# Forgetting attention of a two-model kernel: the decay bias as an extra row of zero-padded queries and keys instead of a separate matmul

**Profile.** How to read it: one execution, slowest core, us unless ns; L and a number is a source line. 1 busy time by engine, 2 the same in 40 slices (tenths; PEclk the granted TensorE clock), 3 DMA queues, 4 the chain that set the end, 5 groups by cost and what they waited for, 6 DMA issues and landing times.

```text
span 1400.4 us, 27560 instructions
## 1 busy us (share of the span) xinstructions
PE 1333.7 (95%) x10230; PEld 1286.6 (92%) x10230; DVE 912.4 (65%) x1513; ACT 806.5 (58%) x1567; POOL 79.6 (6%) x80
## 2 busy tenths in 40 slices
PE   6999999998999999999999899799999899989997
PEld 6999999998999999999999887699999899977887
DVE  5777536866777536777536666577764575566764
ACT  6666534446666536666535554666664443456773
POOL 2000001012000001000001000220000000000000
PEclk9999999999999999999999999899999899999999
DMA  5766653653766643767543332356675253345441
GB/s 198 241 229 240 227 189 111 196 169 108 248 228 237 224 157 102 240 225 246 204 150 113 106 102 72 121 180 235 228 263 176 90 153 118 102 156 167 131 126 46
DMA packets 63441, 240.00 MB, mean 171 GB/s; under 512 B 7120, under 2 KB 8576, under 8 KB 63232
## 3 DMA queue, kind: packets, MB, share of 16 engines
q1 hardware_dynamic: 63168, 238.84, 51.6%
q0 software_dynamic: 192, 0.04, 0.0%
HBM read 237.76 MB, written 1.05 MB: 171 GB/s over the span
## 4 chain that ended last, share of the span: by engine, by line
PE 76%; DVE 11%; ACT 7%; issue 3%; DMA 1%; DVEq 0%; ACTq 0%; SPq 0%
PE bank L1738 19%; PE bank L1740 19%; PE bank L1739 19%; DVE w_lo L1050 5%; PE bank L1745 3%; ACT w_hi L585 2%; ACT ada_raw L661 2%; PE bank L1746 2%; PE bank L1810 2%; PE bank L1811 1%; PE bank L1803 1%; DMA ada_raw<-ada_w 1%; PE bank L2105 1%; DVE ada_raw L1138 1%; DVE arena L1151 1%
## 5 line engine op out<-in xcount | busy, mean ns | idle before, releaser
L1050 DVE TENSOR_TENSOR w_lo<-raw,w_hi 128x1024 fp32r<-128x1024 f32 (+1 forms) x376 | 492.9, 1315 | 336.4 <-ACT w_hi L585 336.1
L1738 PE MATMUL bank<-x_hl,w_hi 128*128 128x272 f32 (+1 forms) x1776 | 516.4, 291 | 14.2 <-DVE w_lo L1050 14.0
L1740 PE MATMUL bank<-x_hl,w_lo 128*128 128x272 f32 (+1 forms) x1776 | 510.9, 288 | 0.0
L1739 PE MATMUL bank<-x_hl,w_hi 128*128 128x272 f32 (+1 forms) x1776 | 509.2, 287 | 0.0
L585 ACT ACTIVATE w_hi<-raw 128x1024 fp32r<-128x1024 f32 (+1 forms) x376 | 413.9, 1107 | 130.6 <-PE bank L1740 109.8
L1738 PEld LDWEIGHTS bank<-x_hl,w_hi 128*128 128x128 f32 x1776 | 335.7, 189 | 17.2 <-ACT arena L621 8.4
L1739 PEld LDWEIGHTS bank<-x_hl,w_hi 128*128 128x128 f32 x1776 | 338.3, 190 | 0.6
L1740 PEld LDWEIGHTS bank<-x_hl,w_lo 128*128 128x128 f32 x1776 | 335.3, 189 | 0.0
L1738 PE MATMUL bank<-a_hi,w_hi 128*128 128x272 f32 (+1 forms) x960 | 278.2, 290 | 14.6 <-DVE w_lo L1050 3.9
L1740 PE MATMUL bank<-a_hi,w_lo 128*128 128x272 f32 (+1 forms) x960 | 274.6, 286 | 0.0
L1739 PE MATMUL bank<-a_lo,w_hi 128*128 128x272 f32 (+1 forms) x960 | 274.1, 286 | 0.0
(11 more groups left out here) (276 smaller groups left out, 1407.5 us busy)
## 6 DMA issues: line engine op xcount, KB each, us to landing
raw<-w SPq DMA_DIRECT2D x312, 512.0 KB, 4.5
raw<-w SPq DMA_DIRECT2D x64, 704.0 KB, 4.6
ada_raw<-ada_w SPq DMA_DIRECT2D x48, 512.0 KB, 3.6
h<-x_in SPq DMA_DIRECT2D x1, 1088.0 KB, 5.0
work<-bands SPq DMA_DIRECT2D x1, 544.0 KB, 7.1
cst<-consts SPq DMA_DIRECT2D x1, 528.0 KB, 4.7
out<-h SPq DMA_DIRECT2D x1, 512.0 KB, 3.0
out<-h SPq DMA_DIRECT2D x4, 128.0 KB, 2.3
```

What stands on the lines that cost most here:

```text
L1050: ve.tensor_tensor(w_lo[:, s, 0:n], raw[:, s, 0:n], w_hi[:, s, 0:n].bitcast(F32), ALU.subtract).then_inc(w_lo_ready, 1)
L1738: te.matmul(dst, w_hi[:, s, a:a + P], rhs_hi, start=first, stop=False)
L1739: te.matmul(dst, w_hi[:, s, a:a + P], rhs_lo, start=False, stop=False)
L1740: return te.matmul(dst, w_lo[:, s, a:a + P], rhs_hi, start=False, stop=last)
```

**Starting point.**

| | before |
|---|---|
| median of 3 runs | 1402.21 us |
| profiled execution: time, span of the core | 1402.24 us, 1400.4 us |
| mean granted TensorE clock | 0.984 |
| TensorE busy | 1333.7 us (95%) |
| VectorE busy | 912.4 us (65%) |
| ScalarE busy | 806.5 us (58%) |
| GpSimd busy | 79.6 us (6%) |
| chain that ended last | TensorE 76%, VectorE 11%, ScalarE 7% |

**Computes.**

```python
def odd_mixer(h, w_in, b_f, qnorm_g, knorm_g, w_out):
    proj = (h @ w_in).astype(jnp.float32)
    q, k, v, g, fl = jnp.split(proj, [FOX_WIDTH, 2 * FOX_WIDTH, 3 * FOX_WIDTH, 4 * FOX_WIDTH], axis=-1)
    hd = lambda t: t.reshape(b_, s_, FOX_HEADS, FOX_HEAD_DIM)
    q = rms_norm_2(hd(q), qnorm_g).transpose(0, 2, 1, 3)
    k = rms_norm_2(hd(k), knorm_g).transpose(0, 2, 1, 3)
    v = hd(v).transpose(0, 2, 1, 3)
    logf = jax.nn.log_sigmoid(fl + b_f.astype(jnp.float32))
    cumf = jnp.cumsum(logf, axis=1).transpose(0, 2, 1)
    for blk in range(s_ // FOX_BLOCK):          # 2 blocks of 128 queries
        logits = (jnp.einsum('bhqd,bhkd->bhqk', q[:, :, q0:q1], k[:, :, :q1]) * scale
                  + cumf[:, :, q0:q1, None] - cumf[:, :, None, :q1])
        probs = jax.nn.softmax(jnp.where(mask, logits, -jnp.inf), axis=-1)
        outs.append(jnp.einsum('bhqk,bhkd->bhqd', probs, v[:, :, :q1]))
    o = jnp.concatenate(outs, axis=2).transpose(0, 2, 1, 3).reshape(b_, s_, FOX_WIDTH)
    o = o * jax.nn.silu(g)
    return o.astype(h.dtype) @ w_out
```

**Change tried.** The queries of a pair go into a tile with one plane for each head, in which the other head's 64 partitions are zero except for one row of ones. The keys of all pairs have a tile of the same form, in which that one row holds the negated cumulated forget gate; GpSimd clears it once, and two DMAs write the rows. The scores of a head are then two float32 matmuls over all 128 partitions, without the bias matmul. Further, the heads' matmuls are ordered head by head instead of alternating, and VectorE splits the next weights and makes the low part of pair p-3 ahead of the softmax of pair p-2.

```diff
--- before.py
+++ after.py
@@ -186,7 +186,7 @@
 
         work = sb("work", [P, 4, T])
 
-        q_n = sb("q_n", [P, SEQ])
+        q_half = sb("q_half", [P, 2, T])
         vn = sb("vn", [P, 3, P])
         small = sb("small", [P, 32])
 
@@ -199,16 +199,11 @@
         HG_CHUNKS = (4, 5, 6, 7, 0, 1, 2, 3)
 
         PAIRS, GATES = 8, 8
-        k_n = arena[:, 0:SEQ]
-        BIAS = P + SEQ
-        bias_rows = arena[:, SEQ:SEQ + PAIRS * BIAS // 2].bitcast(BF16).rearrange("p (j n) -> p j n", j=PAIRS)
+        k_all = arena[:, 0:16 * SEQ].rearrange("p (j e t) -> p j e t", j=PAIRS, e=2)
         gates = arena[:, 16 * SEQ:24 * SEQ]
         fox_in = [arena[:, (24 + i) * SEQ:(25 + i) * SEQ] for i in range(6)]
         probs2 = arena[:, 30 * SEQ:33 * SEQ].rearrange("p (e k) -> p e k", e=2)
         ident_c, causal_c = (arena[:, 33 * SEQ + i * 64:33 * SEQ + i * 64 + 64].bitcast(BF16) for i in range(2))
-        ones_b = arena[:, 33 * SEQ + 128:33 * SEQ + 192].bitcast(BF16)
-        bias_parts = ada_raw[:, :, :].rearrange("p a b -> p (a b)")[0:16, 256:256 + 3 * BIAS // 2].bitcast(BF16).rearrange(
-            "p (k n) -> p k n", k=3)
         probs_t = ada_raw[:, :, :].rearrange("p a b -> p (a b)")[:, 0:6 * P].rearrange("p (e k) -> p e k", e=2)
 
         def fox_bank(u):
@@ -260,7 +255,7 @@
         def names(pairs):
             return [a + str(c) for a, c in pairs]
 
-        pool.phase("setup", ["ones", "eps6", "eps5", "one"])
+        pool.phase("setup", ["ones", "eps6", "eps5", "one", "q_half", "one0", "one1"])
         vec.phase("setup", ["lam", "half0", "half1", "half2", "half3", "subg", "gq", "lbm", "lb0", "lb1", "lb2",
                             "lbs", "lbt", "lbr", "lbq", "lbn", "lamd", "laml"])
         act.phase("setup", ["cond", "lame", "lbe"])
@@ -418,6 +413,7 @@
         vec.phase("hg", HG_VEC)
         pe.phase("hg", ["dg"] + [f"lv{i}" for i in range(LEVELS + 1)]
                  + ["po0", "po1", "pv0", "pl0", "pl1", "ss0", "pv1", "ss1"])
+        pool.phase("cum", ["z0", "z1"])
         vec.phase("eout", ["h0", "h1", "h2", "h3"], 2)
         declare_pre("preo")
         fox_split = QUADS["oin"] * SLOTS
@@ -427,7 +423,7 @@
             return 0 <= j < PAIRS
 
         act.phase("fl0", ["whi"])
-        vec.phase("fl0", ["wlo", "ib", "cb", "ob"])
+        vec.phase("fl0", ["wlo", "ib", "cb"])
         for u in range(GATES):
             act.phase(f"c{u}", ["c"])
             vec.phase(f"d{u}", ["d"])
@@ -435,7 +431,7 @@
                 act.phase("fl", ["exp", "ln"])
                 vec.phase("fl", ["z", "nz", "az"])
             if u == 4:
-                vec.phase("cum", ["logf", "cum", "ncum", "b0", "r0", "b1", "r1", "b2", "bb"])
+                vec.phase("cum", ["logf", "cum", "ncum"])
         for p in FOX_PERIODS:
             u = GATES + 3 * p
             if pair(p):
@@ -461,12 +457,12 @@
             u = GATES + 3 * p
             if pair(p):
                 vec.phase(f"d{u}", ["d"])
+            if pair(p - 3):
+                vec.phase(f"flo{p - 3}", ["lo"])
             if pair(p - 2):
                 vec.phase(f"fs{p - 2}", ["r", "p0A", "p0B", "p1A", "p1B"])
-            if pair(p - 3):
-                vec.phase(f"flo{p - 3}", ["lo"])
             if pair(p - 1):
-                vec.phase(f"fqk{p - 1}", ["q", "k"])
+                vec.phase(f"fqk{p - 1}", ["q0", "q1", "k0", "k1"])
             if pair(p):
                 vec.phase(f"d{u + 1}", ["d"])
                 vec.phase(f"d{u + 2}", ["d"])
@@ -971,7 +967,7 @@
 
             def fox_rms(j):
                 if j:
-                    sc.wait_ge(vec.sem, vec.at(f"fqk{j - 1}", "k"))
+                    sc.wait_ge(vec.sem, vec.at(f"fqk{j - 1}", "k1"))
                 rsqrt(f"fn{j}", bank[5][:, 0:512], r_t[:, :], 1.0 / 64, eps6, (pe.sem, pe.at(f"fn{j}", "n")))
 
             def fox_probs_t(j):
@@ -1555,7 +1551,6 @@
             ve.tensor_tensor(flw_lo[:, :, :], flw[:, :, :], flw_hi[:, :, :].bitcast(F32), ALU.subtract).then_inc(vec.step("fl0", "wlo"), 1)
             ve.tensor_copy(ident_c, ident).then_inc(vec.step("fl0", "ib"), 1)
             ve.tensor_copy(causal_c, con("causal")).then_inc(vec.step("fl0", "cb"), 1)
-            ve.tensor_copy(ones_b, ones[:, :]).then_inc(vec.step("fl0", "ob"), 1)
 
             def whole(u):
 
@@ -1566,7 +1561,7 @@
                 split_next("oin", u // SLOTS, u % SLOTS)
 
             z, nz, az = (pool_a[0:16, i, :] for i in range(3))
-            ls, cum, rest, ncum = (pool_b[0:16, i, :] for i in (1, 0, 2, 3))
+            ls, cum, ncum = (pool_b[0:16, i, :] for i in (1, 0, 3))
             for u in range(GATES):
                 whole(u)
                 fox_split_lo(u)
@@ -1585,18 +1580,6 @@
                     ve.tensor_tensor_scan(cum, ones2, ls, 0.0, ALU.mult, ALU.add).then_inc(vec.step("cum", "cum"), 1)
                     own("cum", "cum")
                     ve.tensor_scalar(ncum, cum, -1.0, None, ALU.mult).then_inc(vec.step("cum", "ncum"), 1)
-                    own("cum", "ncum")
-                    ve.tensor_copy(bias_parts[:, 0, P:BIAS], ncum).then_inc(vec.step("cum", "b0"), 1)
-                    own("cum", "b0")
-                    ve.tensor_tensor(rest, ncum, bias_parts[:, 0, P:BIAS], ALU.subtract).then_inc(vec.step("cum", "r0"), 1)
-                    own("cum", "r0")
-                    ve.tensor_copy(bias_parts[:, 1, P:BIAS], rest).then_inc(vec.step("cum", "b1"), 1)
-                    own("cum", "b1")
-                    ve.tensor_tensor(rest, rest, bias_parts[:, 1, P:BIAS], ALU.subtract).then_inc(vec.step("cum", "r1"), 1)
-                    own("cum", "r1")
-                    ve.tensor_copy(bias_parts[:, 2, P:BIAS], rest).then_inc(vec.step("cum", "b2"), 1)
-                    own("cum", "b2")
-                    ve.tensor_copy(bias_parts[:, :, 0:P], bias_parts[:, :, P:2 * P]).then_inc(vec.step("cum", "bb"), 1)
 
             def fox_softmax(j):
                 ve.wait_ge(act.sem, act.at(f"fe{j}", "e1B"))
@@ -1611,10 +1594,14 @@
             def fox_norm(j):
                 u = GATES + 3 * j
                 ve.wait_ge(act.sem, act.at(f"fn{j}", "r"))
-                ve.scalar_tensor_tensor(q_n[:, :], fox_unit(u), gq[:, :], r_t[:, 0:SEQ], ALU.mult, ALU.mult
-                                        ).then_inc(vec.step(f"fqk{j}", "q"), 1)
-                ve.scalar_tensor_tensor(k_n, fox_unit(u + 1), par("knorm_g"), r_t[:, SEQ:512], ALU.mult, ALU.mult
-                                        ).then_inc(vec.step(f"fqk{j}", "k"), 1)
+                for e in range(2):
+                    ps = slice(64 * e, 64 * e + 64)
+                    ve.scalar_tensor_tensor(q_half[ps, e, 0:SEQ], fox_unit(u)[ps, :], gq[ps, :], r_t[ps, 0:SEQ],
+                                            ALU.mult, ALU.mult).then_inc(vec.step(f"fqk{j}", f"q{e}"), 1)
+                for e in range(2):
+                    ps = slice(64 * e, 64 * e + 64)
+                    ve.scalar_tensor_tensor(k_all[ps, j, e, :], fox_unit(u + 1)[ps, :], par("knorm_g")[ps, :], r_t[ps, SEQ:512],
+                                            ALU.mult, ALU.mult).then_inc(vec.step(f"fqk{j}", f"k{e}"), 1)
 
             def fox_maxima(j):
                 for e in range(2):
@@ -1644,12 +1631,11 @@
                 u = GATES + 3 * p
                 if pair(p):
                     whole(u)
-                if pair(p - 2):
-                    fox_softmax(p - 2)
-                if pair(p):
                     fox_split_lo(u)
                 if pair(p - 3):
                     fox_lower(p - 3)
+                if pair(p - 2):
+                    fox_softmax(p - 2)
                 if pair(p - 1):
                     fox_norm(p - 1)
                 if pair(p):
@@ -1670,6 +1656,13 @@
             gp.memset(eps6[:, :], 1e-6).then_inc(pool.step("setup", "eps6"), 1)
             gp.memset(eps5[:, :], 1e-5).then_inc(pool.step("setup", "eps5"), 1)
             gp.memset(one[:, :], 1.0).then_inc(pool.step("setup", "one"), 1)
+            gp.memset(q_half[:, :, :], 0.0).then_inc(pool.step("setup", "q_half"), 1)
+            gp.wait_ge(pool.sem, pool.at("setup", "q_half"))
+            gp.memset(q_half[64:65, 0, :], 1.0).then_inc(pool.step("setup", "one0"), 1)
+            gp.wait_ge(pool.sem, pool.at("setup", "one0"))
+            gp.memset(q_half[0:1, 1, :], 1.0).then_inc(pool.step("setup", "one1"), 1)
+            gp.wait_ge(pool.sem, pool.at("setup", "one1"))
+
             def zero(phase, prev):
                 if prev:
                     gp.wait_ge(pe.sem, pe.at(*prev))
@@ -1724,10 +1717,15 @@
             ffn_sums(3, ("resa", "ss"))
 
 
-            gp.wait_ge(vec.sem, vec.at("cum", "bb"))
-            for e in range(2):
-                for k in range(3):
-                    gp.dma_start(bias_rows[32 * e + k:32 * e + k + 1, :, :], bias_parts[8 * e:8 * e + 8, k, :]).then_inc(cum_in, 16)
+            gp.wait_ge(pe.sem, pe.at("preo", "ss7"))
```

(29 more changed lines are left out.)

**Forecast.** TensorE was taken to set the pace in the head pairs' periods. 6.4 us for eight pairs (0.8 us each) plus 3 us late softmax less 2 us gate section gave 7.4 us, so 1409.6 us, between 1404 and 1416 us.

**Outcome.** The kernel now needs 0.65% more time.

The changed kernel takes 1411.47 us (median, 1410.83 to 1413.42), the kernel before 1402.41 us in the same comparison: ratio 1.0065, 95% interval 1.0050 to 1.0081. It is 9 us slower, inside the range forecast and 1.9 us above the forecast itself.

The account below looks back on a forecast made before the run.

Parts of the forecast that it names:

- wait for the high part: In a head pair's period, the softmax, placed behind the high part ready at 1321.3 us, would end near 1323 us.
- That TensorE sets the pace: In the head pairs' periods TensorE hardly waits, so whatever lengthens its list there lengthens the kernel.
- The scores 0.3 us dearer a pair: Score matmuls: whole-array 256-column ones add about 0.4 us, 128-column ones 0.15 us; dropping the bias matmul saves 0.27 us.
- The heads 0.5 us dearer a pair: Probabilities times values, written head by head, lose the pairing of neighbouring matmuls, costing 0.5 us a pair.
- The late softmax at 3 us: Softmax behind split and low part: 0.3 us new waiting in each of five periods, 2 us in the last ones.
- The 2 us back in the gate section: Six small VectorE bias steps leave the gate section, where TensorE waits 2.6 us for VectorE; 2 us come back.
- The strongest way to the other side: Full-array matmuls lose nothing, softmax stays covered, only the gate section counts: about 1399.5 us; faster was given 0.08.

**Why the prediction was right, and which of its terms were wrong.**

The forecast was 1409.6 us, slower; measured were 1411.47 us, ratio 1.0065. The direction holds, but that the sum came so near is luck. It had four terms: 2.4 us for dearer score matmuls, 4.0 us for dearer heads (the probabilities times the values) and 3 us for a softmax that comes late, less 2 us for a shorter gate section (from the last norm to the first norm sums). The first was right in size. The heads cost nothing, 4.0 us too much, and the late softmax cost 7.4 us in the profiled executions, 4.4 us too little; these two errors offset each other. The gain in the gate section was 1.2 us in two kernels and did not show in the profiled execution of the changed one.

**The main cause is VectorE's order.** With the softmax put back ahead of the split of the next weights and of the low part in the changed kernel, the ratio to the kernel before fell from 1.0065 to 1.0018, and the order alone in the kernel before gave 1.0085. Inside the order it is the low part of pair p-3, the remainder that VectorE makes of an attention output once ScalarE has made its rounded high part. That high part stands in ScalarE's list behind the high half of the next weights and the two activations of the norm, and everything behind the low part on VectorE waits too: in a period of the trace VectorE stood idle for 0.32 us and then took 0.42 us for the low part. A middle period, from one head pair's norm sums to the next, was longer by as much: 13.40 us against 12.66 us with the order put back. With only the low part moved behind the softmax the ratio was 1.0013 and the middle period 12.66 us too. The prediction had named this wait for the high part; what it had wrong is how much of it TensorE's own work would cover.

**That TensorE sets the pace** held for the kernel before, whose middle period had no wait, and not for the changed one. By its trace a ring sets it there: TensorE's work on a unit, ScalarE's high half of the weights, VectorE's split, the maxima, the exponentials, the next unit's high half, the norm, the high part, the low part, the softmax and the transposes. With the low part taken out of the ring the wait of the middle periods was gone; the other steps are read from the traces alone. The period is 13.40 us with the whole-array score matmuls and 13.40 us with the old ones. In both, the row maxima that the exponentials need start 2.61 us behind the heads, as the split ahead of them on VectorE ends, so by the traces the scores are not part of the ring.

**The scores 0.3 us dearer a pair** was right in size: with the order put back a middle period took 12.66 us against 12.37 us. This cost shows only when the softmax is early; in the changed kernel's middle periods the wait absorbs it.

**The heads 0.5 us dearer a pair** was the step that failed: 4.0 us were forecast for eight pairs and nothing was measured (ratio 0.9995, 0.9983 to 1.0007, with the heads alone written head by head, 0.80 us up to the scores as before). It took the order of the program for the order in the array. The two heads use different halves of the array's columns. The program has two 256-column matmuls here, one for each head, and two matmuls apart; in the trace after, where they stand as four instructions, the first two start 13 ns apart and all four ahead of any 128-column one. The trace does not name the heads, so that the second instruction is the second head's is a reading of these starts. The Trainium skill, "TensorEngine Tiling (Array Packing)", section "Key Properties", says that tiles work independently and that different ones can run their weight loads and matmuls in parallel. The trace agrees, with the four 256-column instructions inside 0.66 us. The Trainium skill, "TensorE: Matmul & The Clock Gate", section "The mechanism", says that matmuls keep program order in start and end. Here the measurement differs from the order in which the kernel is written, since the second head's 256-column instructions start ahead of the first head's 128-column ones.

**The late softmax at 3 us** was mis-sized; its own parts, five times 0.3 us and 2 us, add up to 3.5 us. It argued that TensorE's longer list would hide most of it, and the larger part of that lengthening, the heads at 0.5 of 0.8 us, did not exist. From the traces of the changed kernel and of the same kernel with the order put back, the seven periods from the first norm sums to the last differ by 4.7 us (88.87 against 84.15 us) and the stretch from there to the last transposes by 2.7 us (17.99 against 15.30 us), 7.4 us in all. In that last stretch one wait was 1.31 us, and behind it TensorE's granted clock fell to 0.67 and 0.50 for about 4 us; the heads with their way to the scores took 1.48 instead of 0.80 us, and about 1.2 us of the 2.7 us are the clock's (3.93 us from these heads to the output projection, against 2.74 us at full clock). With the order alone changed in the kernel before, that stretch had a wait of 1.57 us and no lower clock, so the drop does not follow from such a wait each time. The first head pair, which has no low part ahead of it, was not in the estimate at all; there the split alone cost about 1.0 us.

**The 2 us back in the gate section** were 1.2 us: without the six bias steps it took 40.0 us instead of 41.24 us in two kernels that had the changed gate section and the softmax ahead of the low part, since of TensorE's two waits there (1.0 and 1.6 us) only the shorter went. In the profiled execution of the changed kernel a stretch at a granted clock of 0.69 and 0.74 ate that gain (41.32 us).

**The strongest way to the other side**, 1399.5 us with nothing lost on the array and the softmax covered, fails on both conditions. (It takes off 2.7 us for the gate section, where the sum has 2 us.) The softmax was not covered, and with it covered the kernel still measured 1.0013 to 1.0018 of the time before instead of less. By the trace with the order put back that remainder is 1.8 us in the seven periods and 0.6 us in the stretch behind, less the 1.2 us of the gate section; another 1.9 us there lie behind the last transposes, at a low clock. What the half-width norms on VectorE add by themselves was not tried apart; with the order put back the trace shows TensorE waiting 0.3 us for them once, at the last scores.

**What to carry to other kernels.**

On an engine with one ordered list, look at what a moved step itself waits for. Here a 0.42 us step whose input came late from another engine made a middle period 0.74 us longer, while a 1.22 us step in front of the same softmax, whose input came about 1.5 us earlier, cost the middle periods nothing. Once a ring through several engines has become the pace, costs on an engine that waits no longer add: 0.29 us a period of dearer scores only shortened TensorE's wait by as much, from 0.78 to 0.49 us. For matmuls on separate halves of the array, the order in the program did not tell here whether they overlap; read the starts in the trace before charging them in series.

**What the runs showed of the hardware.**

Matmuls on different 64-column halves ran side by side although other matmuls stood between them in the program: four 256-column float32 instructions lay within 0.66 us in either order, where four on the whole array took 1.02 us.

The granted clock of TensorE fell to the lower level in different places of the profiled executions: in the kernel after at 1243 to 1249 us and at 1380 to 1384 us, with the order put back only behind the last transposes (0.50 from 1386 to 1390 us), and in none of these places before. By the stretches that cost 1.3 us in the gate section, 1.2 us in the tail and 1.9 us behind the last transposes, as much as several of the terms that the change was argued from. The 24 runs of the kernel before went from 1401.45 us at a mean clock of 0.987 to 1407.10 us at 0.981, so a single execution can't settle terms of that size; the stretch times and the medians have to be read together.
